# Order of the attention's loads in a decoder layer on eight cores: values of a head first, keys of the head after next second

**Profiler page.** How to read it: one execution, slowest core, us unless ns; L and a number is a source line. 1 busy time by engine, 2 the same in 40 slices (tenths; PEclk the granted TensorE clock), 3 DMA queues, 4 the chain that set the end, 5 groups by cost and what they waited for, 6 DMA issues and landing times. The chain is left out here.

```text
span 862.5 us, 10659 instructions; the slowest of 8 cores (849.4 to 862.5 us)
## 1 busy us (share of the span) xinstructions
PE 792.8 (92%) x4049; PEld 644.7 (75%) x4049; DVE 455.9 (53%) x896; ACT 338.1 (39%) x578; POOL 44.9 (5%) x35
## 2 busy tenths in 40 slices
PE   3949899999999999999999867999996899999998
PEld 3747688887788988888887524665675899999997
DVE  2436887535546856302000266887857555555554
ACT  1416766432224431013111162657754544444441
POOL 0023110000000000000000000000225000000000
PEclk9999999999999999999999997999999999999999
DMA  8974774384342986411177585889752476666621
GB/s 218 273 217 156 232 244 135 98 244 124 96 147 74 273 265 193 147 49 50 49 123 103 189 228 204 294 260 303 243 162 111 127 215 185 188 181 190 193 91 49
DMA packets 113463, 149.31 MB, mean 173 GB/s; under 512 B 8340, under 2 KB 87253, under 8 KB 111317
## 3 DMA queue, kind: packets, MB, share of 16 engines
q1 hardware_dynamic: 109344, 135.30, 53.5%
q0 software_dynamic: 3264, 12.58, 4.2%
q10 hardware_dynamic: 806, 0.77, 0.4%
HBM read 129.55 MB, written 19.08 MB: 172 GB/s over the span
## 5 line engine op out<-in xcount | busy, mean ns | idle before, releaser
L842 PE MATMUL ps_p<-w_hi,h_hi 128*128 128x512 f32 x544 | 219.5, 403 | 3.0 <-ACT done L563 1.5
L842 PE MATMUL ps_p<-w_hi,h_lo 128*128 128x512 f32 x544 | 213.3, 392 | 0.0
L842 PE MATMUL ps_p<-w_lo,h_hi 128*128 128x512 f32 x544 | 212.9, 391 | 0.0
L842 PEld LDWEIGHTS ps_p<-w_hi,h_hi 128*128 128x128 f32 x544 | 106.9, 197 | 23.6 <-ACT done L563 1.9
L842 PEld LDWEIGHTS ps_p<-w_hi,h_lo 128*128 128x128 f32 x544 | 106.8, 196 | 20.9
L842 PEld LDWEIGHTS ps_p<-w_lo,h_hi 128*128 128x128 f32 x544 | 107.2, 197 | 18.9
L563 ACT COPY done<-ps_p 128x512 f32<-128x512 f32 x32 | 18.6, 587 | 149.2 <-PE ps_p L842 101.0
L1743 PE MATMUL ps_h<-h_hi,w_hi 128*128 128x256 f32 x256 | 71.8, 280 | 1.2 <-PEq L1395 1.2
L1705 DVE TENSOR_TENSOR w_lo<-w_raw,w_hi 128x2048 fp32r<-128x2048 f32 x15 | 34.4, 2294 | 71.3 <-ACT w_hi L1673 71.3
L1743 PE MATMUL ps_h<-h_lo,w_hi 128*128 128x256 f32 x256 | 71.7, 280 | 0.0
L1743 PE MATMUL ps_h<-h_hi,w_lo 128*128 128x256 f32 x256 | 71.7, 280 | 0.0
(11 more groups left out here) (165 smaller groups left out, 1194.9 us busy)
## 6 DMA issues: line engine op xcount, KB each, us to landing
w_raw<-in_mlp_w SPq DMA_DIRECT2D x32, 1024.0 KB, 8.0
ada_late<-in_w_ada SPq DMA_DIRECT2D x16, 1024.0 KB, 6.2
bias<-bias_row SPq DMA_DIRECT2D x8, 2048.0 KB, 13.5
ada_early<-in_w_ada SPq DMA_DIRECT2D x8, 1024.0 KB, 15.6
k_t<-done SPq DMA_DIRECT2D x32, 256.0 KB, 3.1
v<-done SPq DMA_DIRECT2D x32, 256.0 KB, 2.5
k_keys<-k_t SPq DMA_DIRECT2D x32, 256.0 KB, 5.7
v_keys<-v SPq DMA_DIRECT2D x32, 256.0 KB, 7.8
```

What stands on the lines that cost most here:

```text
L842: mm = nc.tensor.matmul(ps[u.n % 4][:], h[:, d, tokens], w[:, d], start=(d == 0 and k == 0), stop=(d == DB - 1 and k == 2))
```

**Timings so far.**

- median of the timed runs: 867.02 us
- the profiled execution, its own time: 864.5 us
- its span, slowest core: 862.5 us
- TensorE busy: 792.8 us (92%)
- VectorE busy: 455.9 us (53%)
- ScalarE busy: 338.1 us (39%)
- share of the 16 DMA engines, SyncE's queue (q1): 53.5%

**Task.**

```python
q, k, v = jnp.split(h @ w_qkv, 3, axis=-1)
q = rms_norm(q.reshape(B, S, 8, 2, 64), q_gain) * 64 ** -0.5
k = rms_norm(k.reshape(B, S, 8, 2, 64), k_gain)
v = v.reshape(B, S, 8, 128)
...
s = jnp.einsum('bqhmd,bkhmd->bhmqk', q[:, q0:kv_len], k[:, :kv_len])
s = jnp.where(dist >= 0, s + bias, NEG_INF)       # bias by distance, head and map
p = jax.nn.softmax(s, axis=-1)
p = p[:, :, 0] - lam * p[:, :, 1]                 # two maps of a head
outs.append(jnp.einsum('bhqk,bkhe->bqhe', p, v[:, :kv_len]))
...
return rms_norm(o, sub_gain).reshape(B, S, D_MODEL) @ w_o
```

**Change tried.** Only the order of SyncE's loads in `attend` is changed. The wait for the stored values and the values of head 0 now stand ahead of the keys of head 1. In each later turn the values of head h are issued ahead of the queries and keys of head h+2, and the first half of the output weights is issued after the values of the last head instead of ahead of them. What each load waits for is as before, and no other engine's program is touched.

```diff
+                stored_values(sp)
+                load_v(0)
                 load_qk(1)
-                stored_values(sp)
                 for h in range(HEADS):
                     if h + 1 < HEADS:
                         load_bias(h + 1)
+                    if h:
+                        load_v(h)
                     if h + 2 < HEADS:
                         load_qk(h + 2)
-                    if h == HEADS - 1:
-                        load_wo(0)
-                    load_v(h)
+                load_wo(0)
                 load_wo(1)
```

**Effect.** Slower: a run takes 0.92% more time than it did.

| | before | after |
|---|---|---|
| median of the timed runs taken together (12 each) | 872.52 us | 887.43 us |
| the executions that the ratio compares | 863.43 to 867.02 us (6) | 869.91 to 875.84 us (5) |
| their ratio, 95% interval | 1 | 1.0092 [1.0067, 1.0116] |
| the profiled execution, its own time | 864.5 us | 872.62 us |
| its span, slowest core | 862.5 us | 870.6 us |

The median of 887.43 us contains seven executions in which two cores of one die showed a lower granted clock (0.949 to 0.956) than the others (0.98 to 0.99); the ratio leaves slower executions out on both sides, and it is the figure to explain. On 867 us it is 8.0 us, by its interval 5.8 to 10.1 us, and the spans of the two profiled executions differ by 8.1 us. So the change makes the kernel slower by about 0.9%. No engine is busy for 8 us more: the loss is waiting.

The account below looks back on a forecast made before the run. TensorE was taken as busy through most of the attention, with the change acting only where a load from SyncE's shared queue ends a wait. Sum: 867 - 1 (start) + 6 (output weights) = 872 us, range 864 to 879.

Parts of the forecast that it names:

- this chain: End of attention: output weights issued about 613.7 us, landing near 619; ScalarE stands, exponentials near 622, VectorE and TensorE need them.
- that term in the sum: Output weights at the end: exponentials 7 to 8 us late, 5 to 6 if landing is quick; 6 us taken.
- quick landing: Output weights at the end landing sooner than 5.8 us after issue, making the exponentials only 5 to 6 us late.
- the base of 867 us: Whole kernel: the time before the change, from which the forecast sum 867 - 1 + 6 starts.
- The start: First heads of the attention: a new wait costs about what the old wait shrinks by; 1 us gained in all.
- a new wait: Before the second head: its bias issued some 4 us later, landing perhaps 6 us later.
- the old wait: VectorE idle 11.75 us before the third head's first scores, read as its bias; shrinks by about the new wait's cost.
- The middle: Middle of the attention: values and keys swap places with most of a head's time to spare; nothing.
- The strongest way to the other side: Start and end: third head's bias early enough to remove most of 11.75 us, weights landing in 3 us; about 862 us.

**Why the prediction was right in its mechanism and wrong in its size.**

- **The main cause of the outcome** is that the first half of the output weights is issued behind the last head's values, whose pieces wait for buffers until about 614 us. ScalarE takes these weights in a fixed place ahead of the last exponentials, so it stood 10.91 us for them, and VectorE and TensorE stood behind it. Moving this one load back brought the changed kernel to 0.9993 [0.9975, 1.0011] of the time before; moving it alone in the kernel before gave 1.0096 [1.0067, 1.0125], the whole change 1.0092 [1.0067, 1.0116]. The prediction named this chain: weights out near 613.7 us (measured 614.74), ScalarE standing to about 619 us (620.75), the exponentials near 622 us (623.65).

- **The step that failed is the size of that term in the sum.** From the landing of 5.8 us that the trace before gave, the prediction worked out that ScalarE's wait for the output weights would make the exponentials 7 to 8 us late; then it allowed for a quick landing and took 6 us, carried to the end. The landing took 6.0 us, and 8.35 us were lost at this place, of which 1.3 us came back behind it. Nothing in the rows spoke for the quicker landing, and the term should have stayed at 8 us. With it the forecast rise would have been 7 us; with 6 us it was 5, against 8.0 us (5.8 to 10.1) measured by the ratio on 867 us. In the two traces, 2.0 of the 8.1 us between the spans arise ahead of the attention, where nothing was changed; there the change itself makes 6.1 us.

- **The forecast time** was 872 us with a range of 864 to 879 us. The five executions of the changed kernel that the ratio compares took 869.91 to 875.84 us, so 872 us lies among them, but by luck: the base of 867 us was some 3 us above the middle of the six of before (864.1 us), and the forecast rise of 5 us was 3 us too small. The printed median of 887.43 us lies above the range. The range was built from the terms of the change alone, with no room for a spread between executions, which the three times of before (865.1 to 883.86 us) already showed to be wider than the whole effect.

- **The start was right in its net and wrong in its parts.** The prediction expected a new wait of some 6 us before the second head and an old one before the third head shortened by about as much, 1 us won in all. On the slowest core the trace shows the old wait of 11.75 us gone altogether and a new one of 11.43 us in its place, 0.4 us won, which is less than what the cores differ by. The new wait is longer because of the landing: the second head's bias went out 4.1 us later against the start of the attention, as forecast, but took 16.7 us to land instead of 9.4, 7.3 us more where the prediction allowed some 2. With the new start and middle kept and only the output weights put back, the kernel still waited 11.6 us in the second head and took the time of before: the order of the first loads chooses which head waits. That the wait stays as long because the bytes ahead of the third head's bias are the same is the prediction's reading, and no run tests it.

- **The middle was put at nothing, which holds to within some 2 us.** The values ahead of the keys, from the second head on, gave 1.0018 [1.0005, 1.0031] alone, 1.6 us for which no wait was found, and no loss together with the new start.

- **The strongest way to the other side**, 862 us by a shorter wait for the third head's bias and a quick landing of the weights, did not come: the bias wait only moved, and the landing took 6.0 us, not 3. That it is the place of the wait in ScalarE's program that costs, and not the late transfer, was shown by splitting the weights behind the exponentials, with the loads as late as in the change: 1.0028 [1.0012, 1.0044].

**What to carry to other kernels.**

When a load is moved behind another in one queue, it inherits every wait of the loads in front of it; look for the engine that consumes it and for what stands behind that place in that engine's program, since a wait there holds up work that never needed the load. In a stretch that the transfers nearly fill (the DMA engines were busy for 0.92 of 486 to 511 us in the kernel before), reordering the loads here moved the wait to another head and did not shorten it. Work out such a term from the landing times in the trace and keep it; round neither down nor up for a hope. Forecast the rise apart from the time: a base taken from three executions was some 3 us off here.

**What the runs showed of the hardware.**

A transfer's time to landing differed with what was under way with it: the same 2 MB bias load took 9.4 us for the second head and 20.3 us for the third in the kernel before, and 16.7 and 22.1 us in the changed one. Issuing was slower too with more in flight: in the changed kernel four 256 KB loads took SyncE 1.75 us to issue at 489.37 us, when the queue was nearly empty, and 7.65 us at 502.29 us, behind two such bias loads that had not landed, with no semaphore between the four. The Trainium skill, DMA: Bandwidth & Descriptors, section Queues, rings and completion order, says that each DMA engine takes the descriptors of one queue in ring order. The longer landing of the same bias behind more bytes agrees with that, but no run here isolates it.

TensorE's clock fell after its wait at the end. The stretches of the changed kernel's slowest core (us; busy time and count of TensorE, its weight loads, VectorE, ScalarE and GpSimd; granted clock, DMA share, GB/s):

```profile
616.00:620.00 4.00, 0.00 (x0) 0.00 (x0) 2.65 (x6) 0.00 (x0) 0.00 (x0) 1.00 0.80 246
620.00:624.00 4.00, 1.58 (x6) 1.52 (x7) 0.00 (x0) 3.25 (x6) 2.13 (x1) 0.56 1.03 420
624.00:628.00 4.00, 4.00 (x16) 3.27 (x16) 0.00 (x0) 4.00 (x5) 2.58 (x2) 0.58 1.03 413
628.00:632.00 4.00, 3.34 (x21) 2.59 (x19) 1.78 (x6) 4.00 (x10) 0.00 (x0) 1.00 0.75 298
```

After the 6.58 us without work the granted clock was 0.56 and 0.58 in the next two stretches, which is mostly the lower level of 1.2 GHz, and full again from 628 us. Eight products with the values took 3.62 us there and 1.89 us in the same place before. It cost nothing that shows: ScalarE, busy for most of the last three stretches, set the pace, and its copy at 633.23 us came 9.14 us later than in the kernel before (624.09 us), while the exponentials ahead of it had come 9.44 us later.

An operation of VectorE on 128x16 elements took 0.17 us alone and 2.34 us beside GpSimd's subtraction, in the changed kernel with ScalarE's split moved behind the exponentials. It started at 626.08 us and ended at 628.42 us, just as the subtraction did (628.39 us). In the kernel before, the two combinations that took 2.12 and 1.91 us beside GpSimd's subtractions instead of 0.75 us each ended about 0.55 us after the subtraction. It looks as if the operation of VectorE stood until that of GpSimd was over; that VectorE's busy time is 2.3 us lower in the changed kernel, where the subtractions fell into its wait and the same two combinations took 0.75 us each, fits with this.
